# Value products one tile behind in every attention step, and a reordered start of the projection stage

## The chip, the cores and the metric

The kernel runs on the 8 NeuronCores of one Trainium2 chip. Every core runs the same program on its own data: core c takes batch element c // 2 and one half (2,048 positions) of its 4,096 positions. No core exchanges data with another while it runs. The metric is the device time in microseconds (us) of the slowest core; lower is better. The engines of a core are named as in the profile: PE (TensorE), ACT (ScalarE), DVE (VectorE), POOL (GpSimd) and SP (SyncE, here only an issuer of DMAs).

## The reference, cut to what matters

Two layers. Layer 0 mixes tokens by a Fourier transform beside a differential attention; layer 1 by a spatial gate; each layer then has a SwiGLU feed-forward part (FFN).

```python
hn = rms_norm(x, g)
z  = hn @ w_in                      # Fourier channels | q | k | v
f  = real(fft2(z_fourier))          # positions x the 128 channels of each of 4 groups
logits = q . k                      # 4 heads, two softmax maps j for each head
p  = softmax(logits + bias[t5_bucket(kpos - qpos)])
a  = p[:, :, 0] - lam * p[:, :, 1]
o  = rms_norm(a @ v) * (1 - lam_init)
h  = x + concat(f, o) @ w_out
h  = h + swiglu(rms_norm(h))        # and then the second layer
```

The change touches the computation of z and f's input, and the attention. Far from the diagonal the bias of a 128-key tile is one constant, so it goes into the exponential as a scalar. Within about one tile of the diagonal it differs from element to element; such a tile is called near (or biased) here, and its exponential is multiplied by a table of exponentiated biases.

## The kernel before, in words

**Projections (lines 396 to 624).** The 4,096 positions are 32 tiles of 128, taken in eight groups g of four. For each tile: `load_x` brings 512 KB by DMA on SP's queue into one of two sets of four buffers; `sumsq` squares and sums it on ACT (line 277); `rstd` does a Newton iteration for four tiles at once, twelve small DVE operations (lines 284 to 290); `apply` scales the tile on DVE (line 423); `do_tr` transposes it with eight matmuls (line 432) and copies it out on DVE or ACT in turn. Then, for each group, `proj_k` (line 501, two calls of eight matmuls of 512 columns), `proj_v` (line 523, two calls of sixteen matmuls of 256 columns) and `proj_q` (line 511) make keys, values and queries of heads 0 and 1. `do_tr(n)` also emits `apply(n + 2)`, and `rstd` of the next group ahead of it where that starts. Each engine works off its own instructions in the order in which this Python text emits them.

The Fourier part of group gz is `even_odd(gz)` (line 495, four DVE sums and differences of mirrored tiles into two buffers `eoT`), then `fourier_cols(gz)`: two `proj_z` of sixteen matmuls (lines 535 and 536) with folded weights, and `fold2` (lines 554 and 558 on PE, four DVE operations at line 563). `fold_wz` makes the folded weights `Wzp` once (line 478) from `wzT`. Before the change group g runs the Fourier part of group g - 1, and group 1 makes the folded weights. In group 0 all projections run first; then come `squares(1)`, `rstd(1)`, `apply(4)`, `apply(5)`, twelve filler matmuls (`warm_pe`) and the transposes of group 1. The DMA of the k weights waits for tile 1 of x; the loads of group 1 (`load_x(1)`) are gated on the landing of the k weights.

**Attention (lines 1137 to 1175).** There are 16 iterations (a head and 512 queries), each of 32 key tiles G, two tiles per step c. A step emits, in this order: the exponentials of tiles G and G + 1 on ACT (lines 975, 977; a near tile goes through line 980 into the one buffer `Tn` and is multiplied on DVE, line 981, into the one buffer `Pn`); on PE the logits of tiles G + 2 and G + 3 (`qk`, lines 953 and 954, which run side by side), into two PSUM buffers in turn, so that the logits of G + 2 wait for the exponential of G; then the value products `av` (line 995, eight matmuls of 129 columns for each tile) and other work. That other work comes from a list `fq`: `pump(n)` takes up to n matmuls of the item at its head and stops where an item ends. Its items are, in order, the Fourier transform (line 696), projections for heads 2 and 3 (lines 756, 769), the output projection (line 840, items of four matmuls, each followed by a DVE addition at line 849), and small transposes. All items use one PSUM bank, number 7. What must be done at a step is forced there (`force_until`). The epilogue of an iteration (lines 1014 to 1035, about 30 small DVE operations) is drained three operations per step.

The near tiles stand at even positions (`NEAR_POS`: 8, 12, ...). The product of a near tile is put off into the next step (`pend`), so a step with a near tile has one `av` and up to n + 2 other matmuls, and the step behind it three `av` and n - 2:

```python
n_ += 2 * (1 - len(pend) - (not near[0]))
for g_ in pend:
    av(g_, near=True)
...
pump(n_)
av(G + 1)
```

**Towards the end of the attention**, `ffn0_prep` (line 1106) prepares the first FFN: from its step g0 on it schedules squares on ACT, a Newton iteration, and for eight tiles t at steps g0 + 48 + 4t a scaling on DVE (line 314) into the one buffer `junk`, with eight transposing matmuls (line 1094) put at the head of `fq` at once. What is scheduled past the last tile (511) is run off behind the loop. The FFN (lines 1229, 1231, 1252), the gate of layer 1 and the second FFN follow.

## Time and profile before

| what | us |
|---|---|
| median of 3 runs | 2002.66 |
| lowest and highest run | 1989.3, 2049.34 |
| the profiled execution: its own time | 1990.79 |
| the profiled execution: span of the slowest core (core 6) | 1989.5 |
| spans of the other cores | 1975.6 to 1987.6 |

The profile shows one execution on the slowest core. A span runs from the first to the last instruction; the device time holds it and about a microsecond around it. By line numbers the span falls into the projections (0 to 187 us), the attention (187 to 849), the first FFN (849 to 1330), the gate (1330 to 1520) and the second FFN (1520 to the end). Busy times of PE are modelled from a pipeline, so a PE that is shown busy may still wait; the start times of its instructions say more.

### The profile page before, as it was taken

The numbers are of one execution on the slowest core, as the hardware profiler recorded it, in microseconds if no ns is written. First come the engines' busy times: TensorE is split into PE (matmuls) and PEld (weight loads), VectorE is DVE, ScalarE is ACT, GpSimd is POOL, SyncE is SP. The second block draws the span as 40 slices with busy tenths as digits, with TensorE's granted clock in tenths as the row PEclk, the third lists the DMA queues.
The fourth block names the chain that finished last, engine by engine and source line by source line (L and its number), as shares of the span: only waits on it lengthen the run. The fifth ranks groups of instructions, "written<-read, shape, count | busy, mean of one in ns | idle before, by whom it ended". The sixth has DMA issues, their size and how long they took to land.

```text
span 1989.5 us, 36205 instructions; the slowest of 8 cores (1975.6 to 1989.5 us)
## 1 busy us (share of the span) xinstructions
PE 1856.5 (93%) x12753; PEld 993.9 (50%) x12753; DVE 812.1 (41%) x1698; ACT 896.9 (45%) x1225; POOL 147.7 (7%) x176
## 2 busy tenths in 40 slices
PE   4698899999998988899999999999999999999997
PEld 3476555566655554544444444444444444444443
DVE  2574355455555655742222212222646222221245
ACT  3473778888878889711310111135653131011121
POOL 0000000000000000012100110011121211001100
PEclk7799999999999999999999999999999999999999
DMA  8332311100415000278940564324032896036512
GB/s 193 109 107 56 74 44 49 35 2 7 103 40 176 14 24 24 40 96 99 119 58 11 64 75 54 43 40 67 12 43 35 113 118 86 1 43 81 79 66 105
DMA packets 137054, 129.49 MB, mean 65 GB/s; under 512 B 9777, under 2 KB 116529, under 8 KB 136882
## 3 DMA queue, kind: packets, MB, share of 16 engines
q0 software_dynamic: 112544, 69.22, 28.4%
q1 hardware_dynamic: 24338, 57.96, 9.4%
q8 instruction: 111, 1.82, 0.4%
q14 instruction: 61, 0.50, 0.1%
HBM read 187.97 MB, written 8.39 MB: 99 GB/s over the span
## 4 chain that ended last, share of the span: by engine, by line
PE 80%; ACT 6%; issue 6%; DVE 6%; DMA 1%; DVEq 0%; ACTq 0%; SPq 0%
PE psum L1229 15%; PE psum L1231 15%; PE psum L1252 15%; PE psum L995 10%; PE psum L953 5%; PE psum L1391 3%; ACT arena L975 3%; PE psum L1383 2%; PE psum L756 2%; PE psum L1336 2%; PE psum L840 1%; PE psum L696 1%; PE psum L769 1%; PE psum L501 1%; PE psum L523 1%
## 5 line engine op out<-in xcount | busy, mean ns | idle before, releaser
L1229 PE MATMUL psum<-arena 128*128 128x512 bf16 x1408 | 332.7, 379 | 1.0 <-DVE arena L1014 1.0
L1231 PE MATMUL psum<-arena 128*128 128x512 bf16 x1408 | 332.7, 379 | 0.0
L1235 ACT ACTIVATE arena<-psum 128x512 f32<-128x512 f32 x176 | 104.8, 597 | 501.2 <-PE psum L1229 487.6
L1252 PE MATMUL psum<-arena 128*128 128x512 bf16 x1408 | 310.6, 381 | 0.4 <-PE psum L1231 0.4
L995 PE MATMUL psum<-arena 128*128 128x129 bf16 x4096 | 303.7, 221 | 5.2 <-DVE arena L1014 4.3
L1236 DVE TENSOR_TENSOR arena<-psum,arena 128x512 bf16<-128x512 f32 x176 | 121.3, 691 | 452.9 <-PE psum L1231 438.3
L995 PEld LDWEIGHTS psum<-arena 128*128 128x128 bf16 x4096 | 251.8, 98 | 92.4 <-issue 55.6
L975 ACT ACTIVATE arena<-psum 128x1024 bf16<-128x1024 f32 x244 | 241.3, 1023 | 54.9 <-PE psum L954 54.4
L1231 PEld LDWEIGHTS psum<-arena 128*128 128x128 bf16 x1408 | 137.6, 98 | 166.3
L1229 PEld LDWEIGHTS psum<-arena 128*128 128x128 bf16 x1408 | 137.5, 98 | 166.1 <-issue 1.1
L953 PE MATMUL psum<-arena 64*128 64x512 bf16 x512 | 173.2, 382 | 50.0 <-ACT arena L975 25.6
L1252 PEld LDWEIGHTS psum<-arena 128*128 128x128 bf16 x1408 | 137.4, 98 | 163.8 <-issue 4.2
L977 ACT ACTIVATE arena<-psum,arena 128x1024 bf16<-128x1024 f32 x168 | 179.6, 1113 | 45.1 <-PE psum L954 45.0
L144 POOL DMA_DIRECT2D arena<-w x132 | 101.8, 776 | 1028.5 <-PE psum L1229 577.9
L954 PE MATMUL psum<-arena 64*128 64x512 bf16 x512 | 175.9, 387 | 0.0
L277 ACT ACTIVATE arena<-arena 128x1024 bf16<-128x1024 f32 (+1 forms) x112 | 118.4, 1057 | 68.5 <-DVE arena L1254 60.9
L981 DVE TENSOR_TENSOR arena<-arena 128x1024 bf16<-128x1024 f32 x100 | 122.3, 1223 | 50.0 <-ACT arena L980 26.5
L228 ACT COPY arena<-psum 128x1024 bf16<-128x1024 bf16 x36 | 36.6, 1015 | 226.1 <-PE psum L320 203.9
L1254 DVE TENSOR_TENSOR arena<-psum,arena 128x512 f32<-128x512 f32 x64 | 44.1, 690 | 177.6 <-PE psum L1252 177.6
L980 ACT ACTIVATE arena<-psum 128x1024 f32<-128x1024 f32 x100 | 102.6, 1026 | 26.8 <-PE psum L954 13.5
L953 PEld LDWEIGHTS psum<-arena 64*128 64x128 bf16 x512 | 41.3, 93 | 115.5 <-issue 88.8
L231 DVE CAST arena<-psum 128x512 bf16<-128x512 f32 x52 | 41.1, 790 | 95.3 <-PE psum L769 28.5
(122 smaller groups left out, 1625.7 us busy)
## 6 DMA issues: line engine op xcount, KB each, us to landing
arena<-w POOLq DMA_DIRECT2D x88, 512.0 KB, 9.4
arena<-x SPq DMA_DIRECT2D x48, 512.0 KB, 6.6
arena<-w POOLq DMA_DIRECT2D x44, 256.0 KB, 11.3
arena<-dft SPq DMA_DIRECT2D x8, 1024.0 KB, 6.9
out<-arena SPq DMA_DIRECT2D x16, 512.0 KB, 2.7
arena<-wown SPq DMA_DIRECT2D x8, 576.0 KB, 4.7
arena<-wfo SPq DMA_DIRECT2D x8, 512.0 KB, 9.2
arena<-w_uv POOLq DMA_DIRECT2D x4, 1024.0 KB, 15.8
```

What stands on the lines that cost most here:

```text
L277: k.op("act", lambda: nc.scalar.activation(out=junk, in_=src, func=AF.Square, accum_out=st[0][:, col:col + 1]), reads=srcB, writes=[st[4], ...
L953: k.group("pe", [lambda: nc.tensor.matmul(Lq[i][:, 0:512], lhsT=KTh[h][0:64, ks], rhs=QTh[h][0:64, qs], start=True, stop=True), lambda: nc ...
L954: lambda: nc.tensor.matmul(Lq[i][:, 512:1024], lhsT=KTh[h][64:128, ks], rhs=QTh[h][64:128, qs], start=True, stop=True)],
L975: k.op("act", lambda: nc.scalar.activation(out=Pb[pb], in_=Lq[i], func=AF.Exp), reads=LBs, writes=[PB[pb]])
L977: k.op("act", lambda: nc.scalar.activation(out=Pb[pb], in_=Lq[i], func=AF.Exp, bias=bconst[:, col:col + 1], scale=1.0), reads=LBs + [bcons ...
L981: k.op("dve", lambda: nc.vector.tensor_tensor(out=Pn.rearrange("p (m q) -> p m q", m=2), in0=Tn, in1=eb.unsqueeze(1).to_broadcast([128, 2, ...
L995: return lambda: nc.tensor.matmul(psum[:, c0:c0 + 129], lhsT=P_[:, idx * 128:(idx + 1) * 128], rhs=Vp[h // 2][:, kt, h % 2, 0:129], start= ...
L1229: k.group("pe", [(lambda kk=kk: nc.tensor.matmul(bank(b1), lhsT=w13[sl][:, 0, kk, jj * 128:(jj + 1) * 128], rhs=hnT_[:, kk, ts], start=(kk ...
L1231: k.group("pe", [(lambda kk=kk: nc.tensor.matmul(bank(b3), lhsT=w13[sl][:, 1, kk, jj * 128:(jj + 1) * 128], rhs=hnT_[:, kk, ts], start=(kk ...
L1235: k.op("act", lambda: nc.scalar.activation(out=sil[ss_], in_=bank(b1), func=AF.Silu), reads=[bankB[b1]], writes=[silB[ss_]])
L1236: k.op("dve", lambda: nc.vector.tensor_tensor(out=GT[:, j, ts], in0=bank(b3), in1=sil[ss_], op=ALU.mult), reads=[bankB[b3], silB[ss_]], wr ...
L1252: k.group("pe", [(lambda j=j: nc.tensor.matmul(bank(bi), lhsT=GT[:, j, t * 128:(t + 1) * 128], rhs=W2[j][:, hs_], start=(j == 0), stop=(j ...
```

## The change

In words, from the top of the diff:

1. `load_x(1)` is issued right behind `load_x(0)` with no gate; the v weights wait for tile 1 of group 1; the DMA of `wzT` moves behind `proj_q` of group 0.
2. The squares of group 1 are emitted one at a time (`square1`): two behind `do_tr(3)`, one behind each `proj_k` of group 0. `rstd(1)`, `apply(4)` and `apply(5)` follow; the transposes of group 1 stand between `proj_v`, `proj_q` and behind; the twelve filler matmuls are gone. The squares and scalings of group 2 come at the end of group 0, and the transposes of group 2 between the projections of group 1.
3. Group g (2 to 6) runs the Fourier part of group g - 2; `fold_wz` moves into group 2, `load_lam` into group 3. Group 7 runs the Fourier parts of groups 5, 6 and 7.
4. Near tiles stand at odd positions. Every step does `av(G - 1)`, `pump(n_)`, `av(G)`; the first step of an iteration does `pump(5)`, `av(G)`, the last `av(G - 1)`, `av(G)`, `pump(n_ - 2)`, `av(G + 1)`. `Pn` and `pend` are gone: the product of a near tile's exponential goes into the four buffers `Pb` of all tiles. `load_eb` comes two tiles later.
5. In `ffn0_prep` the scalings stand at g0 + 46 + 6t, and the transposes of a tile go to the head of `fq` two tiles (one step) later.

```diff
-            k.dma("pool", dst, w_in_d[:, c0:c0 + 256].rearrange("(k p) c -> p k c", p=128), reads=[xtB[0][1]] if nm == "k" else [], writes=[wB[nm]])
-        load_x(1, gate=[wB["k"]])
-        k.dma("pool", wzT, wzT_d.rearrange("(g p) d -> p g d", p=128), reads=[xtB[1][1]], writes=[wzTB])
+            k.dma("pool", dst, w_in_d[:, c0:c0 + 256].rearrange("(k p) c -> p k c", p=128), reads={"k": [xtB[0][1]], "v": [xtB[1][1]], "q": []}[nm], writes=[wB[nm]])
+            if nm == "k":
+                load_x(1)
...
+        def square1(g, t):
+            if t == 0:
+                normY[g] = stat_set()
+            sumsq(normY[g], t, xt[g % 2][:, t, :], [xtB[g % 2][t]])
...
         do_tr(3)
+        square1(1, 0)
+        square1(1, 1)
...
-            if g > 0:
-                even_odd(g - 1)
-            if g == 2:
-                load_lam()
             if g == 0:
                 proj_k(0)
+                square1(1, 2)
                 proj_k(1)
-                proj_v(0)
-                proj_v(1)
-                proj_q()
-                squares(1)
+                square1(1, 3)
                 rstd(1)
                 apply(4)
                 apply(5)
-                warm_pe(12)
-                for t in range(4):
-                    do_tr(4 + t)
-                continue
+                proj_v(0)
+                do_tr(4)
+                proj_v(1)
+                do_tr(5)
+                proj_q()
+                k.dma("pool", wzT, wzT_d.rearrange("(g p) d -> p g d", p=128), reads=[xtB[0][1]], writes=[wzTB])
+                do_tr(6)
+                do_tr(7)
                 squares(2)
                 rstd(2)
                 apply(8)
                 apply(9)
+                continue
+            if g == 1:
+                proj_k(0)
                 proj_k(1)
                 squares(3)
+                proj_v(0)
                 do_tr(8)
+                proj_v(1)
+                do_tr(9)
+                proj_q()
+                do_tr(10)
+                do_tr(11)
+                continue
+            if g == 3:
+                load_lam()
+            if g < 7:
+                even_odd(g - 2)
+                proj_k(0)
+                if g == 2:
+                    fold_wz(0, 2)
                 do_tr(n0)
                 proj_k(1)
...
+                do_tr(n0 + 3)
+                proj_q()
+                fourier_cols(g - 2)
+            else:
+                even_odd(5)
+                proj_k(0)
+                proj_z(5, 0)
+                even_odd(6, (0,))
+                proj_k(1)
+                proj_z(5, 1)
+                even_odd(6, (1,))
+                fold2(3)
+                proj_v(0)
+                proj_z(6, 0)
+                even_odd(7, (0,))
+                proj_v(1)
+                proj_z(6, 1)
+                even_odd(7, (1,))
+                fold2(2)
+                proj_q()
                 fourier_cols(7)
...
-        NEAR_POS = {0: [(i, 8 + 4 * i) for i in range(5)] + [(16, 28)],
...
+        NEAR_POS = {0: [(i, 9 + 4 * i) for i in range(5)] + [(16, 29)],
...
-                k.op("dve", lambda: nc.vector.tensor_tensor(out=Pn.rearrange("p (m q) -> p m q", m=2), in0=Tn, in1=eb.unsqueeze(1).to_broadcast([128, 2, 512]), op=ALU.mult),
-                     reads=[TnB, ebB], writes=[PnB])
+                k.op("dve", lambda: nc.vector.tensor_tensor(out=Pb[pb].rearrange("p (m q) -> p m q", m=2), in0=Tn, in1=eb.unsqueeze(1).to_broadcast([128, 2, 512]), op=ALU.mult),
+                     reads=[TnB, ebB], writes=[PB[pb]])
...
-                if t >= 1:
+                if t == 0:
+                    drain(1000)
+                else:
                     force_until(lambda: t - 1 in trd)
                 nt_apply((st, box["Y"]), t, t, gvF, NX["gvFB"], junk, junkAB)
-                fq.insert(0, nt_tr_item(t))
+                at(g_now[0] + 2, lambda: fq.insert(0, nt_tr_item(t)))
 
             for t in range(8):
-                at(g0 + 48 + 4 * t, lambda t=t: one(t))
+                at(g0 + 46 + 6 * t, lambda t=t: one(t))
...
-            if first:
-                pump(4)
-            n_ += 2 * (1 - len(pend) - (not near[0]))
-            for g_ in pend:
-                av(g_, near=True)
-            pend = []
-            if near[0]:
-                pend.append(G)
+            if c % 16 == 0:
+                pump(5)
+                av(G)
+            elif c % 16 == 15:
+                av(G - 1)
+                av(G)
+                pump(n_ - 2)
+                av(G + 1)
             else:
+                av(G - 1)
+                pump(n_)
                 av(G)
-            if not first:
-                pump(n_)
-            assert not near[1]
-            av(G + 1)
```

## Rows read from the trace of the kernel before

**Rows 1.** The profile's page: its first line.
```profile
span 1989.5 us, 36205 instructions; the slowest of 8 cores (1975.6 to 1989.5 us)
```
**Rows 2.** Windows: stretch, length, busy PE, PEld, DVE, ACT, POOL, clock, DMA share, GB/s.
```profile
55.40:94.00 38.60, 26.59 (x231) 18.16 (x232) 18.67 (x45) 17.06 (x29) 0.00 (x0) 0.70 0.37 107
108.80:123.50 14.70, 14.70 (x131) 11.21 (x130) 11.43 (x27) 10.01 (x18) 0.00 (x0) 1.00 0.42 144
168.30:187.00 18.70, 18.36 (x142) 13.29 (x141) 8.83 (x20) 5.52 (x10) 0.55 (x1) 1.00 0.04 6
187.00:207.60 20.60, 12.00 (x85) 6.40 (x86) 3.62 (x8) 11.07 (x11) 2.96 (x4) 0.76 1.05 191
207.60:517.30 309.70, 296.16 (x3039) 188.76 (x3037) 155.15 (x360) 250.69 (x256) 1.63 (x2) 0.99 0.13 33
597.10:849.00 251.90, 214.98 (x2246) 132.37 (x2246) 151.59 (x350) 204.94 (x218) 4.60 (x6) 1.00 0.21 56
```
**Rows 3.** Timeline of the projections: start, us, engine, line, shapes, count, idle before.
```profile
27.16 5.28 PE L501 MATMUL psum<-arena 128*128 128x512 bf16 x16 [1.35 <-ACT arena L228]
...
48.44 1.01 PE L432 MATMUL psum<-arena 128*128 128x128 bf16 x8 [9.45 <-DVE arena L423]
...
55.46 6.47 PE L501 MATMUL psum<-arena 128*128 128x512 bf16 x16 [1.46 <-ACT arena L228]
...
69.39 1.01 PE L432 MATMUL psum<-arena 128*128 128x128 bf16 x8 [7.45 <-DVE arena L423]
...
86.41 1.89 PE L535 MATMUL psum<-arena 128*128 128x260 bf16 x8 [4.28 <-ACT arena L228]
```
**Rows 4.** Waits, PE to 187 us, then SP to 210: waiter, releaser, us, times, longest.
```profile
PE psum L432 <- DVE arena L423: 31.7, 6, 12.2
...
SPq L86 <- DMA arena<-w_in: 15.6, 1, 15.6
```
**Rows 5.** Waits of PE from 207 to 849 us.
```profile
PE psum L953 <- ACT arena L975: 25.6, 57, 0.7
PE psum L953 <- ACT arena L977: 12.6, 25, 1.4
PE psum L1094 <- DVE arena L314: 7.0, 7, 1.5
```
**Rows 6.** Timeline of PE, 641 to 661.5 us: three even steps, later one near pair.
```profile
641.83 0.39 PE L953 MATMUL psum<-arena 64*128 64x512 bf16 x1
642.83 1.03 PE L840 MATMUL psum<-arena 128*128 128x512 bf16 x4
...
649.25 0.39 PE L953 MATMUL psum<-arena 64*128 64x512 bf16 x1
...
654.19 0.39 PE L953 MATMUL psum<-arena 64*128 64x512 bf16 x1
...
657.15 1.08 PE L995 MATMUL psum<-arena 128*128 128x129 bf16 x16
...
659.05 0.39 PE L953 MATMUL psum<-arena 64*128 64x512 bf16 x1
```
**Rows 7.** Timeline of ACT, 641 to 657 us: exponentials of both kinds and a near one.
```profile
644.79 2.12 ACT L977 ACTIVATE arena<-psum,arena 128x1024 bf16<-128x1024 f32 x2 [0.30 <-PE psum L954]
...
652.05 1.02 ACT L980 ACTIVATE arena<-psum 128x1024 f32<-128x1024 f32 x1 [0.23 <-DVE arena L981]
...
654.74 1.94 ACT L975 ACTIVATE arena<-psum 128x1024 bf16<-128x1024 f32 x2 [0.75 <-PE psum L954]
```
**Rows 8.** Timeline of DVE, 639 to 672 us: a residual addition, a near tile's multiplication.
```profile
651.87 0.69 DVE L849 TENSOR_TENSOR arena<-psum,arena 128x512 f32<-128x512 f32 x1
...
654.48 1.23 DVE L981 TENSOR_TENSOR arena<-arena 128x1024 bf16<-128x1024 f32 x1
```
**Rows 9.** Timeline of PE at the attention's end, 840 to 852 us.
```profile
848.98 1.89 PE L1229 MATMUL psum<-arena 128*128 128x512 bf16 x8 [0.96 <-DVE arena L1014]
850.70 1.68 PE L1231 MATMUL psum<-arena 128*128 128x512 bf16 x7
```

More of the change, by code:

```diff
@@ L489, in build, with even_odd @@
             gB = [hnTB[tile_of(4 * g + t)] for t in range(4)]
-            def even_odd(gz):
-                for t in range(2):
+            def even_odd(gz, ts=(0, 1)):
+                for t in ts:
                     a = pairs[gz][t]
@@ L597, in build @@
                 apply(9)
+                continue
+            if g == 1:
+                proj_k(0)
                 proj_k(1)
                 squares(3)
+                proj_v(0)
                 do_tr(8)
[L601 removed]
+                proj_v(1)
[11 more added lines that the diff above has]
+                    fold_wz(0, 2)
                 do_tr(n0)
                 proj_k(1)
+                if g == 2:
+                    fold_wz(2, 4)
                 if g + 2 < 8:
                     squares(g + 2)
[L606 to L621 removed]
+                do_tr(n0 + 1)
+                proj_v(0)
+                if g == 2:
+                    fold_wz(4, 6)
+                do_tr(n0 + 2)
+                proj_v(1)
+                if g == 2:
+                    fold_wz(6, 8)
+                do_tr(n0 + 3)
[10 more added lines that the diff above has]
+                fold2(3)
+                proj_v(0)
+                proj_z(6, 0)
+                even_odd(7, (0,))
+                proj_v(1)
+                proj_z(6, 1)
+                even_odd(7, (1,))
+                fold2(2)
+                proj_q()
                 fourier_cols(7)
[L623 to L624 removed]
         def mm_item(fns, rd, fin, load=None):
@@ L871, in build @@
         a_t = view(187.75, [128, 512], BF16)
-        Pn = view(197, [128, 1024], BF16)
         PB = [k.tile("P%d" % i, 165 + 2 * i, 2) for i in range(4)]
-        PnB = k.tile("Pn", 197, 2)
         TnB = k.tile("Tn", 173, 4)
@@ L887, in build @@
         OTH_NEAR = {(16, 3): 0, (31, 3): 1, (16, 0): 2}
-        NEAR_POS = {0: [(i, 8 + 4 * i) for i in range(5)] + [(16, 28)],
-                    1: [(3 + i, 8 + 4 * i) for i in range(6)],
-                    2: [(7 + i, 8 + 4 * i) for i in range(6)],
-                    3: [(16, 4), (11, 8), (12, 12), (13, 16), (14, 20), (31, 24), (15, 28)]}
+        NEAR_POS = {0: [(i, 9 + 4 * i) for i in range(5)] + [(16, 29)],
+                    1: [(3 + i, 9 + 4 * i) for i in range(6)],
+                    2: [(7 + i, 9 + 4 * i) for i in range(6)],
+                    3: [(16, 5), (11, 9), (12, 13), (13, 17), (14, 21), (31, 25), (15, 29)]}
         orders = []
@@ L918, in build @@
                 if i_ > 0:
-                    at(32 * i_ - 3, lambda h_=h_: load_eb(h_))
+                    at(32 * i_ - 1, lambda h_=h_: load_eb(h_))
                 at(32 * i_ + 6, lambda h_=h_: exp_eb(h_))
@@ L980, in softmax_tile, with av @@
                 k.op("act", lambda: nc.scalar.activation(out=Tn.rearrange("p m q -> p (m q)"), in_=Lq[i], func=AF.Exp), reads=LBs, writes=[TnB])
-                k.op("dve", lambda: nc.vector.tensor_tensor(out=Pn.rearrange("p (m q) -> p m q", m=2), in0=Tn, in1=eb.unsqueeze(1).to_broadcast([128, 2, 512]), op=ALU.mult),
-                     reads=[TnB, ebB], writes=[PnB])
-            return ebB is not None
-        def av(G, near=False):
+                k.op("dve", lambda: nc.vector.tensor_tensor(out=Pb[pb].rearrange("p (m q) -> p m q", m=2), in0=Tn, in1=eb.unsqueeze(1).to_broadcast([128, 2, 512]), op=ALU.mult),
+                     reads=[TnB, ebB], writes=[PB[pb]])
+        def av(G):
             it = G // 32
@@ L989, in av @@
             kt = orders[qc][pos]
-            P_, PB_ = (Pn, PnB) if near else (Pb[G % 4], PB[G % 4])
+            P_, PB_ = Pb[G % 4], PB[G % 4]
             rd = [PB_, vbuf(h, kt), onesB[h // 2]]
@@ L1145, in build @@
                     fn()
-                near.append(softmax_tile(g_))
+                softmax_tile(g_)
             if c + 1 < NC_:
```

24 lines of the change are left out of this document (removed).

## The prediction

> **What bounds the kernel now.** I read the page first, then the windows by stage, the waits of PE, and the timeline where the waits lie. The sum below is made against the profiled execution: span 1989.5 us [rows 1], 1.3 around it, 1990.8 in all. That is 12 us under the median of the three runs shown (2002.66) and close to the lowest.
>
> The projections have two regimes. From group 3 on a group takes 14.7 us with PE busy throughout and the clock full (the window from 108.8 us is one of four alike) [rows 2]. Ahead of that PE waits for scaled tiles: 31.7 us at line 432 [rows 4], of which 9.45 before the transposes of group 1 and 7.45 before those of group 2; then 4.28 before the first Fourier product, for the copies of the folded weights [rows 3]. The longest, 12.2, lies before 27 us and is untouched. The window from 55.4 to 94 us shows what such gaps do to the clock: 0.70 granted, a mixture of 1.2 and 2.4 GHz, where later groups have 1.00 [rows 2].
>
> At 187 us PE and ACT stand for about 20 us, with the DMA engines full: tables for the Fourier transform and the biases come in. Only there and in the projections is a DMA what ends a wait for long.
>
> In the attention a step needs two exponentials, 1.94 to 2.12 us of ACT [rows 7], and the exponentials wait for logits while the logits wait for exponentials: 25.6 + 12.6 us of PE's idle time end with an exponential [rows 5]. Three even steps of two value products and four other matmuls take 649.25 - 641.83 = 7.42, that is 2.47 each. A near pair with four other matmuls over two steps takes 659.05 - 654.19 = 4.86 [rows 6]. By work alone it would need 2 x 2.47 less four matmuls at 0.215 (eight take 850.70 - 848.98 = 1.72 [rows 9]), so 4.08: the uneven filling of the two steps costs 0.8. At the end of the attention PE waits 7.0 for the scalings of the next FFN's input [rows 5].
>
> **The projections, part by part.** I follow the start of each group. A k, v or z pair costs 16 x 0.215 = 3.4 at full clock, q 1.7, a tile's transposes 0.6 (half a microsecond more at half clock, 1.01 [rows 3]).
>
> Group 0: two k calls from 27.2 to 32.4 [rows 3], the first v call to 34.1. The chain squares, Newton, one scaling took 9.45 from the last projection to the first transposes [rows 3]; now it starts at 27 on ACT and DVE beside the k calls, but the copies of k stand between the squares on ACT and wait for their matmuls, some 3 us. So the first transposes come at 39.4, PE waits 5.3, and the clock falls as it did around the 4.28 gap. v, q and four transposes at a mixed clock end at 48, and the last copy lets group 1 start at 49 (before: 55.5).
>
> Group 1: k, k, v to 54.4. The chain for group 2 starts only behind the copy of the last tile, at 49, and takes 9.45 again: 58.6, a wait of 4.2 (7.45 before), with the clock low behind it. Rest of v, q, transposes: group 2 starts at 68.5.
>
> Group 2 holds k, v, q, z, transposes 2.4, the folded weights (96 matmuls of at most 64 columns, an estimate of 3 from the 0.215 for 512): 18. DVE has copies, a Newton iteration, four scalings and the sums in one order, so I keep 1.5 of waits for scalings and 3 of the 4.28 at the folded weights. Group 3 starts at 91.5.
>
> Group 3 is 14.7 plus 2.5, because the small operations of `load_lam` now stand ahead of the sums on DVE. Groups 4 to 6 are 14.7 each: 153. Group 7 has the Fourier parts of three groups, 3.4 more than its 18.7 [rows 2]: it ends at 175, **12 us** earlier. "Two groups late" itself moves work and removes none. Bounds: 22, if the 9.45 + 7.45 + 4.28 go whole and the clock holds; 4, if only group 0's 6.5 are kept and `load_lam` takes 2.5.
>
> The gate on `load_x(1)` held SP for 15.6 us until the k weights had landed [rows 4]; without it x of group 1 may come by so much earlier, ahead of the squares at 27. The transfers behind it, of the v and q weights, of x for group 2 and of `wzT`, are wanted at 32, 45, 49 and 70, so I cost them at nothing; their cover is the time from 10 us on, and without it each microsecond of lateness counts whole. SP's wait began when x of group 0 had been issued, some 3 us into the span, so the k weights landed at about 19, some 9 us after their issue, while x of group 1 was held back. The Trainium skill (DMA: Bandwidth & Descriptors, Queues, rings and completion order) says that a DMA engine takes packets from the queues in turn, so the ungated x would halve their rate: k at 28, 1 us late, and the sum would be 35 instead of 36; no run here shows it yet.
>
> The stretch from 187 to 207.6 [rows 2] keeps its 20.6: the table loads wait for buffers that the last products of group 7 still free last, and the exponential of the bias table stays at tile 6. Cost nothing, place 12 us earlier.
>
> **The attention.** An even step costs 2.47 with four other matmuls, and I take 2.03 with none (the mean of half the sum of 1.94 and 2.12 [rows 7]): 0.11 for each. Up to step 127 the list holds 176 Fourier matmuls, 96 for q and k and 128 halves for v: 400 of 512 columns, of which some 10 fall ahead of 207.6. The 125 steps from 207.6 to 517.3 then cost 125 x 2.03 + 390 x 0.11 = 297, plus 4 for the bias tables' exponentials: 301 against 309.7 [rows 2], **9 us** less. Bounds: 0 (the waits only change place) and 20 (half of the waits on exponentials). Steps 128 to 159 hold 96 more: **3 us** less by the same line.
>
> From step 160 the list holds 32 output items, and three times 8 more become free during the loop: 224 matmuls. 96 x 2.03 + 224 x 0.11 = 220; the eight squares cost ACT some 10, bias tables 5, the late transposes 3. By the list's counts g0 lies near 430, so the last two tiles of `ffn0_prep` fall behind the loop: one more scaling and one more transposing there, 4 beside the 1 now [rows 9]. In all 243 against 251.9 [rows 2], and three items more are done in the loop than now, 12 x 0.215 = 2.6: **12 us** less. Bounds 4 and 20. The 7.0 at line 1094 [rows 5] are in this: the transposes enter the list a step later. What the list gains in speed it loses in part when it runs dry near step 210, and ACT alone sets the step.
>
> What is queued behind the moved products: on PE `av(G - 1)` now follows the logits, and its exponential is long done for a plain tile. For a near tile the multiplication on DVE has one exponential less of slack. The table load at 2 tiles later still has 3.5 steps before its use; its cover is those 8 us. Behind 849 nothing else changes.
>
> Sum: 12 + 9 + 3 + 12 = 36; 1990.8 - 36 = **1955**. That is 1.8% under the profiled execution, 2.4% under the median.
>
> **Rivals.**
> *Slower: the near product comes late.* The exponential at 652.05 ended at 653.07, its multiplication began at 654.48, behind other DVE work, and ended at 655.71; PE wanted it at 657.15 [rows 6 to 8]. The 1.4 of slack shrinks by an exponential, 1.0, to 0.4, and faster filling adds an addition of 0.69 per step. If PE waits 0.8 at each of the 100 near tiles, 80 come back: 2035. From 0.36 each the gain is gone, from 0.77 it is 2% slower. Against it: before, DVE is busy 152 of 252 us in the last stretch [rows 2]. The Trainium skill (TensorE: Matmul & The Clock Gate, Architectural detail) calls DVE a strict FIFO, so a near product can't overtake; the trace agrees as far as the 1.4 us go that it stood there.
> *The projections give nothing:* DVE, 78% busy in a steady group [rows 2], takes over as PE fills and the Fourier work piles up in group 7: about 1967.
> *The attention gives nothing:* the circle of logits and exponentials, not the filling, sets the step: 1979.
> *More:* the clock holds at 2.4 GHz through groups 1 and 2, and the last stretch gains 20: 1990.8 - 22 - 9 - 3 - 20 = 1937.
>
> **How the numbers follow.** Chances: the forecast 0.55 (1943 to 1970), more 0.12, no gain in the projections 0.14, none in the attention 0.14, slower 0.05. The range 1933 to 1985 holds the forecast, "more" and both partial cases to their further bounds; it leaves out the slower case and the tails. A measurement of this kernel can tell about 2% from no change. Against the median, 2% faster is 1963 and below: most of the forecast case and all of "more", 0.5 in all; within 2% 0.45; slower 0.05.
>
> **What would show it.** Right: idle before line 432 for groups 1 and 2 near 5 and 4 us, group 3's start near 92, the first logits near 175; steps of 2.4 to 2.5 with four other matmuls whether near or not, near pairs no longer at 4.86; PE's waits on exponentials at 25 us or below; two transposings behind the loop. Wrong: value products (line 995 of before) that wait for the near multiplication, a table load that holds ACT at tile 6 of a head, groups of over 15 us between 92 and 153, or a first k call that waits for its weights.

## The result, and the profile after

The changed kernel takes 1981.40 us (median of 13 runs, lowest 1979.66), the kernel before on the same chip 1990.79: a ratio of 0.995, 95% interval 0.9936 to 0.9965. The forecast of 1955 asked for 36; 9.4 came. In some executions a few cores run at a lower clock, so the lowest times stand beside a ratio that such a run widens, and windows are read on a core that kept its clock.

The profile after, first its first line:

```profile
span 1979.9 us, 35974 instructions; the slowest of 8 cores (1972.6 to 1979.9 us)
```

The span is 9.6 shorter than that of [rows 1]. The stretches in which this happens are cut where a pair of logits begins: the first pair, pairs 5, 128 and 160 counted from 0 (row 5, row 128 and row 160 below and in the expectations), and then the first FFN matmul. The windows after, on core 6 as those of before (columns as in [rows 2]; the first two lie in the projections, the second is group 7):

```profile
49.40:94.70 45.30, 33.50 (x320) 24.95 (x321) 26.23 (x63) 24.90 (x43) 0.00 (x0) 0.85 0.41 122
...
155.80:180.70 24.90, 22.30 (x173) 16.47 (x176) 13.60 (x30) 6.71 (x12) 1.31 (x2) 1.00 0.04 7
...
180.73:202.74 22.01, 13.76 (x89) 6.79 (x91) 3.70 (x6) 11.55 (x11) 2.17 (x3) 0.69 0.97 177
202.74:507.10 304.36, 290.81 (x2980) 187.64 (x3005) 153.75 (x358) 251.21 (x253) 1.64 (x2) 1.00 0.12 31
507.10:587.64 80.54, 74.34 (x734) 45.31 (x745) 45.46 (x108) 65.69 (x66) 0.00 (x0) 1.00 0.31 84
587.64:842.10 254.46, 217.50 (x2231) 138.45 (x2258) 152.76 (x354) 207.37 (x218) 4.61 (x6) 0.98 0.23 59
```

and the same four attention stretches in the kernel before:

```profile
187.03:210.39 23.36, 14.79 (x98) 7.86 (x99) 4.46 (x8) 11.63 (x11) 2.93 (x4) 0.73 0.93 168
210.39:515.11 304.72, 291.18 (x2997) 185.70 (x2997) 153.59 (x358) 248.43 (x253) 1.63 (x2) 1.00 0.12 32
515.11:597.11 82.00, 74.44 (x746) 45.09 (x746) 45.58 (x108) 64.79 (x66) 0.00 (x0) 1.00 0.31 81
597.11:848.98 251.87, 214.95 (x2246) 132.35 (x2246) 151.57 (x350) 204.94 (x218) 4.60 (x6) 1.00 0.21 56
```

| stretch | before | after | gain | forecast | gain by the medians of the 8 cores |
|---|---|---|---|---|---|
| to the first logits | 187.03 | 180.73 | 6.3 | 12 | 5.7 |
| first logits to row 5 | 23.36 | 22.01 | 1.35 | 0 | 0.8 |
| row 5 to row 128 | 304.72 | 304.36 | 0.4 | 9 | -0.3 |
| row 128 to row 160 | 82.00 | 80.54 | 1.5 | 3 | 1.5 |
| row 160 to the FFN | 251.87 | 254.46 | -2.6 | 8.9 | 0.4 |
| FFN to the end (span less its start) | 1140.5 | 1137.8 | 2.7 | 2.6 | 1.6 |

The forecast's 12 for the last part of the attention is split here into its two terms, 8.9 (251.9 less 243) and the 2.6 of three output items, which it rounded up. The sum of the gains is 9.6. The last column takes the same marks on all eight cores of both traces, and it matters in one row. From row 160 to the FFN every core took 251.84 to 252.07 before, and takes 249.95 to 254.46 after, and core 6 is the longest of them; so a difference of 2 or 3 us there between two single cores says little, and medians of the eight cores are given below. From row 5 to row 160 the cores of these two runs agree within 0.8. Look at the third row first: PE was 96% busy there before (291.18 of 304.72) and is so after. PE's timeline after, at the places that matter (columns as in [rows 3]):

```profile
27.26 5.72 PE L508 MATMUL psum<-arena 128*128 128x512 bf16 x16 [1.35 <-ACT arena L228]
...
40.01 1.01 PE L437 MATMUL psum<-arena 128*128 128x128 bf16 x8 [5.29 <-DVE arena L428]
...
49.45 3.61 PE L508 MATMUL psum<-arena 128*128 128x512 bf16 x16 [1.49 <-ACT arena L228]
...
58.74 0.92 PE L437 MATMUL psum<-arena 128*128 128x128 bf16 x8 [3.93 <-DVE arena L428]
...
67.30 1.89 PE L508 MATMUL psum<-arena 128*128 128x512 bf16 x8 [1.46 <-DVE arena L288]
...
84.11 1.01 PE L437 MATMUL psum<-arena 128*128 128x128 bf16 x8 [3.82 <-ACT arena L228]
...
94.71 1.46 PE L508 MATMUL psum<-arena 128*128 128x512 bf16 x6
...
790.30 1.07 PE L1023 MATMUL psum<-arena 128*128 128x129 bf16 x16 [2.13 <-DVE arena L1010]
...
837.62 1.01 PE L1122 MATMUL psum<-arena 128*128 128x128 bf16 x8 [3.31 <-DVE arena L314]
...
842.10 2.58 PE L1254 MATMUL psum<-arena 128*128 128x512 bf16 x7 [0.22 <-issue]
```

Lines 508, 437 and 428 are 501, 432 and 423 of before; 982 and 1023 are 953 and 995; 1004, 1006 and 1009 are 975, 977 and 980; 1010 is 981; 1122 is 1094; 1254 is 1229. Groups 1, 2 and 3 start at 49.45, 67.30 and 94.71. The two waits for scaled tiles are 5.29 and 3.93, where [rows 3] had 9.45 and 7.45. A new one of 3.82 stands at 84.11, behind ACT, in place of the 4.28 of before. Behind the loop PE waits for two scalings, transposes at half the clock (1.01 for eight, against 0.61 in later groups) and starts the FFN at 842.10. ACT's timeline shows what held it in group 2 and at the first bias table:

```profile
75.32 1.07 ACT L228 CAST arena<-psum 128x512 bf16<-128x512 f32 x2 [5.45 <-DVE arena L231]
...
195.64 1.25 ACT L931 ACTIVATE arena<-arena 128x1152 f32<-128x1152 f32 x1 [4.53 <-DMA arena<-wown]
```

PE's waits from 202.7 to 842.5 us (columns as in [rows 4]):

```profile
PE psum L982 <- ACT arena L1006: 14.7, 25, 2.0
PE psum L982 <- ACT arena L1004: 12.0, 25, 1.1
PE psum L982 <- ACT arena L1009: 11.9, 28, 1.3
PE psum L1122 <- DVE arena L314: 5.6, 2, 3.3
PE psum L1023 <- DVE arena L1010: 3.2, 2, 2.1
```

The waits on exponentials were 38.2 in the two rows of [rows 5] (38.7 with a third, 0.5 behind line 980) and are 38.6 now: they have moved among the lines and have not gone. The 7.0 at the transposes (seven waits) became 5.6 (two), both behind the loop.

### The profile page after: what moved, and what is told of

Read it like the earlier page. It is cut to its first block, busy times and chain, and to the rows that moved or that the text cites. A ratio compares the mean times of both kernels' runs of the same rounds, so it can differ in the third digit from the quotient of the medians.

```text
span 1979.9 us, 35974 instructions; the slowest of 8 cores (1972.6 to 1979.9 us)
## 1 busy us (share of the span) xinstructions
PE 1846.3 (93%) x12563; PEld 999.5 (50%) x12741; DVE 810.9 (41%) x1698; ACT 903.4 (46%) x1225; POOL 149.9 (8%) x176
## 4 chain that ended last, share of the span: by engine, by line
PE 80%; ACT 7%; issue 6%; DVE 5%; DMA 2%; DVEq 0%; ACTq 0%; SPq 0%
PE psum L1254 15%; PE psum L1256 15%; PE psum L1277 15%; PE psum L1023 9%; PE psum L982 5%; PE psum L1416 3%; PE psum L1408 3%; PE psum L871 2%; ACT arena L1006 2%; PE psum L787 2%; ACT arena L1004 2%; PE psum L1361 2%; ACT arena L1009 1%; PE psum L727 1%; PE psum L800 1%
## 5 line engine op out<-in xcount | busy, mean ns | idle before, releaser
L1023 PE MATMUL psum<-arena 128*128 128x129 bf16 x4096 | 316.5, 222 | 4.9 <-DVE arena L1010 3.2
L982 PE MATMUL psum<-arena 64*128 64x512 bf16 x512 | 175.6, 383 | 49.5 <-ACT arena L1006 21.1
L983 PE MATMUL psum<-arena 64*128 64x512 bf16 x512 | 178.0, 388 | 0.0
L1009 ACT ACTIVATE arena<-psum 128x1024 f32<-128x1024 f32 x100 | 102.3, 1023 | 0.7 <-DVE arena L1010 0.6
```

Source lines behind the costliest of these rows:

```text
L982: k.group("pe", [lambda: nc.tensor.matmul(Lq[i][:, 0:512], lhsT=KTh[h][0:64, ks], rhs=QTh[h][0:64, qs], start=True, stop=True), lambda: nc ...
L983: lambda: nc.tensor.matmul(Lq[i][:, 512:1024], lhsT=KTh[h][64:128, ks], rhs=QTh[h][64:128, qs], start=True, stop=True)],
L1009: k.op("act", lambda: nc.scalar.activation(out=Tn.rearrange("p m q -> p (m q)"), in_=Lq[i], func=AF.Exp), reads=LBs, writes=[TnB])
L1023: return lambda: nc.tensor.matmul(psum[:, c0:c0 + 129], lhsT=P_[:, idx * 128:(idx + 1) * 128], rhs=Vp[h // 2][:, kt, h % 2, 0:129], start= ...
```

## The experiments

**The two halves of the change, apart.** Against the changed kernel, the first takes everything from the list of other work on (the attention, `ffn0_prep`) as it was before, the second everything ahead of it.

```diff
-            if c % 16 == 0:
-                pump(5)
-                av(G)
...
+            n_ += 2 * (1 - len(pend) - (not near[0]))
+            for g_ in pend:
+                av(g_, near=True)
...
```

```diff
+        load_x(1, gate=[wB["k"]])
...
+                warm_pe(12)
...
-                fourier_cols(g - 2)
+                fourier_cols(g - 1)
```

> The projections of the changed kernel with the attention of the kernel before. Theory (the two parts add up, the projections bring 6.3 of the gain): first logits at 180.7 us as in the changed kernel, step row 128 of the attention about 508.8 (6.3 ahead of 515.11), end of the last value product and start of the feed-forward about 6 earlier than before, time 6 us under the kernel before. Rival (the earlier start runs into the transfers at the attention's start and is lost there): first logits at 180.7, but row 128 at 513 to 515, time within 2 us of before. Rival (the attention of the kernel before gains more from an early start, so the new attention is what costs): time 9 us or more under before.

> The projections of the kernel before with the attention and the feed-forward's preparation of the changed kernel. Theory (the new step order brings little: about 1 in the first half, 1.5 in rows 128 to 159, 4.4 in rows 160 to 255, and gives 7 back behind the loop, 2.7 from items no longer left over): first logits 187.0, row 128 at about 514, last epilogue copy about 841, feed-forward start about 849, time 2 to 3 us under the kernel before. Rival (as predicted before the result: 24 us from the attention): time about 24 under. Rival (the value product of a biased tile waits for VectorE and the new order costs): time equal to before or above.

Projections alone: 1982.62, ratio 0.9976 (0.9952 to 0.9999; its lowest is 6.4 under the lowest of before). Attention alone: 1988.30 against 1990.31, ratio 1.0016 (0.9979 to 1.0052; lowest 1.5 under). By medians that is 7.7 and 2.0 under before, together 9.7 against 9.4 for the whole change: the parts add up, as the first theory says, though the ratio of the second alone can't be told from 1. Windows of the projections alone (core 4), then of the attention alone (core 7):

```profile
204.18:509.52 305.34, 291.13 (x2996) 185.56 (x2996) 153.47 (x358) 248.62 (x253) 1.64 (x2) 1.00 0.11 31
```

```profile
209.72:513.91 304.19, 292.50 (x3005) 187.56 (x3005) 153.92 (x358) 251.10 (x253) 1.63 (x2) 1.00 0.12 31
```

Old steps and new steps take the same 304 to 305 us whatever stands ahead of them, on every core of these two runs, and the new start is worth about what it brings at the first logits.

**Where even steps could have led: no biased tiles.** Both kernels, with every biased tile treated as a plain one, so that this bias is missing from the result. The trace has 100 such tiles (line 1010 runs 100 times after the change), not the 57 of the first expectation.

```diff
+            if ebB is not None:
+                ebB = col = None
             if ebB is None and col is None:
```

> The kernel before with no biased tile treated as such: all 57 or so tiles near the diagonal take the plain exponential, with no product on VectorE and no value product held back, so every step has four other matmuls; the bias of those tiles is left out of the result. It shows the most that even steps can bring. Theory (first half bound by the sum of TensorE's work, 291.5 busy of 305; waits there only 11 us and not from the biased pairs): rows 5 to 128 shorter by at most 2 of 304.7; rows 160 to 224 shorter by the 3 per iteration that fell in the changed kernel, but the list empty earlier and the last rows as long or longer; last epilogue 3 to 6 earlier than before, time 3 to 6 us under. Rival (the uneven filling does cost the 24 us of the prediction's attention terms, and the changed kernel loses them in something else that it added): rows 5 to 128 shorter by 8 or more, time 15 to 25 us under the kernel before.

> The changed kernel with no biased tile treated as such (plain exponential, no product on VectorE; that bias is left out of the result). Theory (the products one tile behind are hidden but for two that stand behind the feed-forward's scalings, 3.2 us): rows 5 to 128 and 160 to 224 equal within 1, rows 224 to 255 shorter by 2 to 4, time 2 to 4 us under the changed kernel. Rival (the biased tiles in the new order still hold TensorE: 11.9 us of waits stand behind their exponentials): rows 5 to 128 shorter by 4 or more, time 8 to 12 us under.

The kernel before so changed has even steps throughout: ratio 0.9978 (0.9961 to 0.9995), 1985.39 against 1992.23, lowest 1981.70 against 1988.90. The changed one: 1978.44, lowest 1976.91, ratio 0.9945. Window of the first, on core 0:

```profile
210.45:513.05 302.60, 292.06 (x3004) 186.06 (x3005) 97.18 (x309) 248.55 (x253) 1.63 (x2) 1.00 0.12 34
```

and of the second, on core 5, with the last stretch of the changed kernel on the same core below:

```profile
201.06:505.42 304.36, 292.67 (x3005) 187.90 (x3005) 97.31 (x309) 252.10 (x253) 1.63 (x2) 1.00 0.12 35
...
586.31:835.38 249.07, 216.21 (x2257) 136.75 (x2257) 109.50 (x315) 208.02 (x218) 4.59 (x6) 1.00 0.24 59
```

```profile
585.06:836.48 251.42, 217.43 (x2258) 137.27 (x2258) 152.71 (x353) 207.09 (x218) 4.59 (x6) 0.98 0.23 61
```

Even steps, with no product on VectorE at all, shorten the first stretch by 2.1 (304.72 to 302.60) and not by 9. From row 128 to 160 they win 2.2 (82.00 to 79.82), and from row 160 to the FFN nothing by the medians (251.87 and 251.97); the rest of its 6 us comes behind that (span 1983.7 less 847.41, so 1136.3 against 1140.5), where 32 output matmuls are left over in place of 44. In the changed kernel the first stretch is 304.36 with biased tiles (core 6) and 304.36 without: there the products are hidden wholly. In the last stretch they cost 2.4 on core 5 and 2.1 by the medians (251.45 to 249.31), a part of which is the late product at 790.30 and its like. Both first theories hold in this, for the first stretch (at most 2; within 1) and for the time.

**What the tables' exponentials cost.** The changed kernel without them; the tables go into the products as loaded.

```diff
         def exp_eb(h):
+            return
...
         def exp_ebo(h):
+            return
```

> The changed kernel without the exponentials of the bias tables (8 of 1.27 and 12 of 0.72 us on ScalarE; the tables go into the products as loaded, so the biased tiles are wrong by that). Theory (an exponential that is inserted among the tiles makes TensorE wait, as both run nearly level, and the rest of the first half is TensorE's own work): rows 5 to 128 shorter by 2 to 3, rows 128 to 255 by 4 to 7 with the table load at 799 no longer waited for on ScalarE, the 5 us wait at 198 gone from ScalarE; time 8 to 13 us under the changed kernel. Rival (TensorE's work alone sets the pace): rows 5 to 128 and 160 to 224 equal within 1, time 4 to 6 us under, from the two load waits only.

The three lowest runs took 1963.5 to 1965.1 (ratio over all 0.9895, 0.9831 to 0.9959), 16 to 18 under the changed kernel's median, and 16 lowest against lowest. A window on core 0:

```profile
196.71:496.72 300.01, 290.96 (x3007) 187.81 (x3005) 154.85 (x359) 246.35 (x246) 1.63 (x2) 1.00 0.11 33
```

Seven activations fewer take 4.86 off ACT's busy time (251.21 to 246.35) and 4.35 off the stretch, although PE is busy 97% of it and ACT 82%. All eight cores agree (299.98 to 300.19, against 304.33 to 304.64). My figure of 8 to 13 was too low; that of the rival, 4 to 6, more so. An exponential slipped in between two tiles is paid almost in full.

**The price of a step.** The changed kernel with fixed numbers of other matmuls in the first iterations.

```diff
             n_ = 4 if c >= 160 or fstate["done"] < goal else 3
+            if 16 <= c < 64:
+                n_ = (0, 2, 3)[c // 16 - 1]
+            elif 64 <= c < 80:
+                n_ = 5
+            elif 80 <= c < 112:
+                n_ = 4
```

> The changed kernel with a fixed number of other matmuls in the steps of the first iterations: none in steps 17 to 30, two in 33 to 46, three in 49 to 62, five in 65 to 78, four up to 111, and as before the experiment from there. It reads the price of a step off the trace. The line of the prediction (2.03 with none, 0.11 for each matmul): a step of 2.03, 2.25, 2.36, 2.58 and 2.47 with 0, 2, 3, 5 and 4. Theory (up to some number the matmuls are hidden behind the exponentials and cost nothing, beyond it each costs its whole 0.215): 2.05 to 2.2 with none and with two, about 2.2 with three, 2.41 with four, 2.63 with five; so that even filling wins only where a step falls under about three.

The list is emptied by force ahead of step 129, so its time (1996.68) says nothing. Three whole iterations by the windows, with almost none, with two and with four, and the starts of pairs of steps with none, two, four and five:

```profile
229.66:264.40 34.74, 29.11 (x329) 18.78 (x327) 16.21 (x43) 31.98 (x33) 0.00 (x0) 1.00 0.11 34
264.40:301.73 37.33, 34.54 (x354) 20.46 (x353) 18.79 (x46) 33.16 (x34) 0.00 (x0) 1.00 0.00 1
...
381.46:420.84 39.38, 38.32 (x383) 23.77 (x382) 20.48 (x52) 32.05 (x33) 0.88 (x1) 1.00 0.14 22
```

```profile
252.09 0.39 PE L982 MATMUL psum<-arena 64*128 64x512 bf16 x1
...
256.20 0.39 PE L982 MATMUL psum<-arena 64*128 64x512 bf16 x1
...
282.98 0.39 PE L982 MATMUL psum<-arena 64*128 64x512 bf16 x1
...
287.37 0.39 PE L982 MATMUL psum<-arena 64*128 64x512 bf16 x1
...
404.57 0.39 PE L982 MATMUL psum<-arena 64*128 64x512 bf16 x1
...
409.40 0.39 PE L982 MATMUL psum<-arena 64*128 64x512 bf16 x1
...
360.55 0.39 PE L982 MATMUL psum<-arena 64*128 64x512 bf16 x1
...
365.80 0.39 PE L982 MATMUL psum<-arena 64*128 64x512 bf16 x1
```

Half the differences: 2.05 with none, 2.20 with two, 2.41 with four, 2.62 with five. With three, three steps from 325.52 to 332.61 give 2.36 each. So 0.09 a matmul on the average of the first four and the full 0.21 for the fifth: a bent line, without the flat start that I expected. The line of the prediction (2.03, 2.25, 2.36, 2.47, 2.58) is close for a quiet step. Whole iterations have 320 matmuls of their own (64 for logits, 256 for products), so the three windows hold 9, 34 and 63 others; 16 x 2.03 + 0.11 each would be 33.5, 36.2 and 39.4, and measured are 34.74, 37.33 and 39.38. The iteration with three holds 42 and takes 37.90 (37.1 by the line), the one with five 64 and 41.83 (39.5). So the line is right for the iteration with four in a step, 0.8 to 1.2 too low with fewer, and 2.3 too low with up to five.

**How the items are cut.** The changed kernel, and the one with the three mends below, with items of nine taken three at a time and the others four at a time.

```diff
+            if c < 128:
+                nx_ = fstate["cur"] or next((i_ for i_ in fq if i_["fns"]), None)
+                n_ = 3 if nx_ is not None and len(nx_["fns"]) == 9 else 4
```

> The changed kernel with one line added: up to step 127 an item of nine matmuls is taken three at a time and every other item four at a time, in place of four or three by the running total, so that items end with a full step where they can. Theory (what the first half loses over the price of a regular step lies at the short steps where an item ends: 4, 4 and 1 matmuls take about 7.33 against 7.05 for 3, 3 and 3, and 3, 4 and 1 as much against 2 x 2.41 and a free step for 4 and 4): the Fourier part shorter by 0.3 an item, the q, k and v items at 2.41 throughout; rows 5 to 160 shorter by 4 to 8, time 4 to 8 us under the changed kernel. Rival (the sum of work sets the time and not how it is cut): rows 5 to 160 equal within 1.5, time within 2 us.

> The kernel with the three mends and the same line for the items. Theory: as far under the three mends (1960.3) as the line alone is under the changed kernel, 4 to 8, so about 1954. Rival (cutting does nothing): 1959 to 1961.

1980.50 (ratio 0.994, 0.9915 to 0.9965) and 1961.66 (0.9845, 0.9798 to 0.9891), against 1981.40 and 1960.29 without the line: no difference that the runs can tell. Up to row 160 the trace shows 382.47 for the two stretches that take 384.90 after, 2.4 less; by the end nothing of it is left. The theory, 4 to 8 us, fell.

**The scalings at the end.** The eight scalings 4 tiles apart again, as in the kernel before.

```diff
-                at(g0 + 46 + 6 * t, lambda t=t: one(t))
+                at(g0 + 46 + 4 * t, lambda t=t: one(t))
```

> The changed kernel with the eight scalings of the feed-forward's first block 4 tiles apart from g0+46 in place of 6, so that the last stands at about tile 504 and none falls behind the loop. Theory (the 7.7 us between the last epilogue and the feed-forward are the two late scalings and their transposes): that gap falls from 7.7 to about 1, the end of the loop moves by at most 1, time 5 to 7 us under the changed kernel. Rival (the end is set by the loop's own work, and what leaves the end lengthens the loop by as much): the gap falls, the last epilogue copy comes 4 to 6 later than 834.4, time within 2 us of the changed kernel.

1972.73, ratio 0.9913 (0.9899 to 0.9926): 8.7 under the changed kernel, more than expected. The last stretch and the first FFN matmuls, on core 4 (eight of them in 1.89 here, where after the change the first seven, at 842.10, take 2.58):

```profile
590.26:834.78 244.52, 216.99 (x2257) 136.73 (x2257) 151.50 (x351) 207.76 (x218) 3.63 (x5) 0.99 0.19 56
...
834.78 1.89 PE L1254 MATMUL psum<-arena 128*128 128x512 bf16 x8
```

Nothing is left behind the loop, and the stretch that took 254.46 on core 6 takes 244.52, 7.4 less than before the change. By the medians it falls from 251.45 to 244.65, so by 6.8; the FFN, no longer started at a lowered clock, is 2.1 shorter from its start to the end (1138.1 to 1136.0). Together that is 8.9, about the 8.7 of the time.

**The folded weights.** Their eight copies into eight buffers.

```diff
-        WzpB = k.tile("Wzp", 177, 8)
+        WzpB = k.place(177, 8, [Buf("Wzp") for _ in range(8)])
...
-                evac(Wzp[:, kk, :], bk, [bankB[bi]], [WzpB], eng="act" if kk % 2 else "dve")
+                evac(Wzp[:, kk, :], bk, [bankB[bi]], [WzpB[kk]], eng="act" if kk % 2 else "dve")
```

> The changed kernel with the eight copies of the folded weights written to eight buffers of their own in place of one that all share, so that no copy waits for the one before on the other engine. Theory (ScalarE stood 5.45 us behind VectorE's copy, the group's other evacuations behind it, TensorE 3.8 at 84.1): group 3 starts about 3 earlier, at 91 to 92 in place of 94.7, first logits at 177 to 178 in place of 180.7, time 2 to 3 us under the changed kernel. Rival (the copies are late because VectorE has the scalings and Newton steps ahead of them, and ScalarE the squares): group 3 at 93.5 to 95, first logits 180 or later, time within 1 us of the changed kernel.

Ratio 0.995 (0.9932 to 0.9969); the three lowest runs took 1978.06 to 1978.75, some 3 under the changed kernel. PE on core 4:

```profile
63.88 1.89 PE L508 MATMUL psum<-arena 128*128 128x512 bf16 x8 [1.46 <-DVE arena L288]
...
82.21 1.57 PE L542 MATMUL psum<-arena 128*128 128x260 bf16 x8 [2.84 <-DVE arena L489]
87.37 0.81 PE L508 MATMUL psum<-arena 128*128 128x512 bf16 x3
```

Group 2 takes 23.5 where it took 27.4 (67.30 to 94.71), so 3.9 less, though a new wait of 2.84 for VectorE takes back part: there the last copies of the folded weights stand behind a Newton iteration and a scaling. The theory holds; the remainder is VectorE's order, as the rival had it.

**The bias table's exponential.** Two tiles later in an iteration, as its load is.

```diff
-                at(32 * i_ + 6, lambda h_=h_: exp_eb(h_))
+                at(32 * i_ + 8, lambda h_=h_: exp_eb(h_))
```

> The changed kernel with the exponential of the own-tile bias table two tiles later in an iteration (position 8 in place of 6; its first use is at position 9). Theory (ScalarE stands behind the table's load, 4.96 us of TensorE's wait at 198 and 1.97 at 799, because the load was issued two tiles later while the exponential stayed): the wait at 799 goes, the wait at the start shrinks by up to 2.4 (two tiles at 1.2), first logits to row 5 about 2 shorter, iteration of rows 240 to 255 about 2 to 3 shorter; time 3 to 5 us under the changed kernel. Rival (the stall moves to the product of the first biased tile on VectorE, now waited for one tile behind): TensorE waits about as long for that product, time within 1 us of the changed kernel.

Ratio 0.994 (0.9907 to 0.9972); the six lowest runs 1974.8 to 1976.0, some 6 under the changed kernel.

```profile
180.74:198.54 17.80, 12.38 (x88) 6.13 (x90) 2.48 (x5) 10.98 (x11) 2.17 (x3) 0.81 1.15 215
...
584.73:835.60 250.87, 215.93 (x2232) 137.98 (x2259) 152.93 (x354) 207.61 (x218) 4.60 (x6) 0.98 0.23 59
```

These are windows of core 2; the start is 4.2 shorter than on core 6 after the change, and 4.6 by the medians (20.75 to 16.19). The last stretch is 3.6 shorter than on core 6, but only 0.8 by the medians (251.45 to 250.68). The theory holds at the start, with a larger gain than the two tiles alone, which was not explained; of the 2 to 3 that it expected at the end little came.

**The three mends together**, with a fourth edit, four matmuls a step from step 128 on.

```diff
-            n_ = 4 if c >= 160 or fstate["done"] < goal else 3
+            n_ = 4 if c >= 128 or fstate["done"] < goal else 3
```

> The changed kernel with the three mends together (scalings 4 tiles apart, eight buffers for the folded weights, the table's exponential two tiles later), and four other matmuls a step from step 128 on, so that the 12 matmuls forced at step 159 fall away. Theory (the three losses lie in three places and add up: 8.7 + 3 + 6 measured one by one): 1981.4 - 17.7 = about 1964, first logits at 176 to 177.5, no gap over 1 us between the last epilogue and the feed-forward. Rival (what is won ahead runs into the list of other work, which then is dry earlier, and ScalarE sets the steps): 1968 to 1972.

1960.29, ratio 0.9849 (0.9835 to 0.9863): 30 under before, 21 under the changed kernel, somewhat more than the sum of 17.7. It is faster than both.

```profile
176.83:192.16 15.33, 12.45 (x90) 6.12 (x90) 2.48 (x5) 10.84 (x11) 2.17 (x3) 0.78 1.15 219
192.16:495.57 303.41, 291.97 (x3004) 188.11 (x3003) 155.21 (x359) 251.85 (x254) 1.63 (x2) 1.00 0.12 32
495.57:573.52 77.95, 73.32 (x746) 45.68 (x746) 45.20 (x109) 65.17 (x66) 0.00 (x0) 1.00 0.41 110
```

The start of the attention is 6.7 shorter than after the change. Row 128 to row 160, which no single mend shortened by more than 0.3, is 2.6 shorter (80.54 to 77.95): that is the fourth edit's place, and about what the time has over the sum. Row 5 to row 128 takes 303.41: about what it takes in every kernel that keeps its work.

## Why the prediction was wrong, step by step

**Right.** The starts of groups 1 and 2 (49 and 68.5 forecast, 49.45 and 67.30 measured), the two waits left (5.3 and 4.2; 5.29 and 3.93), and groups 3 to 6 (61.3 in all; 61.1). The 7.0 at line 1094 gone from inside the loop, and two tiles behind it. The three output items: 32 output matmuls are left over for the time behind the FFN's start, 12 fewer than before, and from there to the end it is 2.7 shorter on core 6 and 1.6 by the medians (2.6 forecast). The ungated `load_x(1)`: the first k call begins at 27.26, against 27.16 in [rows 3].

By the prediction's estimate from the turn-taking of queues in the Trainium skill (DMA: Bandwidth & Descriptors, Queues, rings and completion order) that call would have come 1 us late. The trace agrees with the direction and not with the size: the k weights landed 13.1 us after their issue at 10.07, where before it was 8.9 after 10.41. So they came 4 us later and not 9, at 23.2, ahead of the call, which waits 1.35 for ACT and not for its weights.

**The projections, 12 forecast, 6.3 came.** Two terms failed. Group 2 was to take 23 (its terms as written add up to 22.5) and takes 27.4: I kept 3 of the 4.28 at the folded weights as a wait of the Fourier product, and overlooked that all eight copies write one buffer. So each copy on ACT waits for the one ahead of it on VectorE, ACT stands 5.45, and the evacuations behind it hold PE 3.82 and let its clock fall (0.85 granted from 49.4 to 94.7, and the transposes behind the wait take 1.01); buffers of their own give 3.9 back. Group 7 was to take 22.1 by PE's work and takes 24.9 with PE busy 22.30: the piled Fourier work leaves 2.6 of waits that I had costed at nothing. The trace puts 2.3 of them down to VectorE (1.15 for the sums of `even_odd`, 1.13 for the last of `fold2`); no run tried to remove them.

**Row 5 to row 128, 9 forecast, 0.4 came.** The failed step is the price of the steps. The 9 is what the line of 2.03 a step and 0.11 a matmul leaves under the time before, and the line is itself 8 too low for the stretch (123 x 2.03 + 390 x 0.11 + 4 = 297 against 304.4). The 4 for the tables in it was right (4.35), and the line fits quiet steps and the iteration with four in a step; what it misses is an iteration whose steps are partly filled. Cutting the items evenly brought 2.4 up to row 160 and nothing by the end, so that is a part of it at most; how the rest divides between the ends of iterations and the short steps stays open. The loss that even steps were to remove was also too large: for the 0.8 of an uneven pair I took four matmuls off at PE's full price (0.215) to get 4.08; at the price of two in each step it is 2 x 2.20 = 4.40, so about half the loss. And one pair was carried over to all: evening out every pair of the kernel before wins 2.1. The rival "the attention gives nothing" had the mechanism, for this stretch: PE and ACT wait on each other across two logits buffers, and 38.2 of waits became 38.6, where 25 or below was to show that the forecast is right. That its 1979 comes so near 1981 is partly luck: it keeps 12 for the projections, which gave 6.3, and gives the attention nothing, where the FFN's start and rows 128 to 160 gave a little.

**Row 160 on, 12 forecast, 0.1 came** (2.7 from the output items, less 2.6; 2.0 by the medians). Even steps did here what they were to do, and it brought little. One iteration (rows 176 to 191) and the one from row 224, the output matmuls alone, on core 3 before and then after:

```profile
631.31:670.56 39.25, 11.14 (x40) 3.02 (x40) 1.00 0.10 35
...
751.78:794.20 42.42, 10.30 (x36) 2.57 (x36) 1.00 0.08 26
```

```profile
623.02:662.25 39.23, 14.54 (x56) 4.79 (x56) 1.00 0.10 36
...
743.16:781.91 38.75, 1.03 (x4) 0.35 (x4) 1.00 0.10 30
```

The first holds 16 more matmuls in the same time, so the list is empty earlier; the second has 4 in place of 36 and is 3.7 shorter; ACT is busy 37.21 of its 38.75, so little more was left to win there. From row 160 to the last pair of logits the gain is 5.9 by the medians (246.52 to 240.60), where the forecast's terms leave some 13 (238 for the loop, against 251.9 less the 1 behind it): the line is too low here as well. From there to the FFN it is 5.5 longer (5.34 to 10.86), where the forecast added 4: that mechanism was forecast, its size not. Two tiles' scalings and transposes run there one after the other with nothing beside them, and the clock falls (eight transposes in 1.01); moving them back takes 6.8 off the stretch by the medians, and 2.1 off the FFN.

**A cost put at nothing.** "The table load at 2 tiles later still has 3.5 steps before its use": true of its use, but the exponential stayed at tile 6. Moving the exponential with the load wins 4.2 at the start of the attention (4.6 by the medians) and 0.8 from row 160 on. The first of these was no loss against the kernel before, which stood there as long (23.36): it is a gain that the change left lying.

**The slower rival** came to 3.2 us in two waits, not 100. Where it struck, at 790.30, the product stood on VectorE behind a scaling of the FFN's input (from 787.74, 1.28 long). That it can't overtake is what the Trainium skill says (TensorE: Matmul & The Clock Gate, Architectural detail, on VectorE's strict order), and the trace agrees with 2.13 us of wait.

## What to carry to other kernels

Where two engines wait on each other through two buffers, the idle time seen on the busier one is a ceiling for what a better order can win and not a sum to be collected: here even steps won 2.1 of 13.5 (304.7 less the 291.2 that PE was busy). If a step takes in more work at the same time, ask when that work runs out, and which engine sets the steps from then on. If a load is moved later, move its first consumer by as much, and if a chain is stretched in a loop, count what falls behind the loop, where nothing hides it. Copies that write disjoint parts of one tracked buffer are ordered across engines; give each its own (3.9 us here). And compare a stretch on all cores before explaining 2 or 3 us of it.

## What the hardware showed that I had not expected

An activation slipped into the attention costs nearly its whole length although ACT is busy only 82% of the time: 4.35 us of 4.86 from row 5 to row 128, and some 16 us of the time for 18.7 us of table exponentials (8 of 1.27 and 12 of 0.72), a part of which is the waits for their loads. ACT's idle time from row 5 to row 128 lies in 128 gaps, half of them under 0.44 us, seven of 0.72 or more and none of 1.27, so hardly one could take an exponential; that this is the reason was not tested by itself.
